# Bias lines read by position, compression in one stream of groups, key low parts on VectorE, eight token buffers, a new order of the work

**Trace summary.** One profiled execution on the slowest core, in us unless ns is written; L12 is line 12 of the kernel. 1 busy time (PEld: TensorE's weight loads), 2 busy tenths in 40 slices (PEclk: granted clock), 3 DMA queues, 4 the chain that ended last, 5 costly groups with the idle time before them and its releaser, 6 DMA issues.

```text
span 313.2 us, 5412 instructions; the slowest of 8 cores (298.1 to 313.2 us)
## 1 busy us (share of the span) xinstructions
PE 272.9 (87%) x1884; PEld 243.2 (78%) x1884; DVE 188.6 (60%) x403; ACT 178.8 (57%) x514; POOL 141.0 (45%) x181
## 2 busy tenths in 40 slices
PE   0269999999999999986888997995798999999966
PEld 0225799997778898975886997994688999779966
DVE  0275464514499994298848977693775266865231
ACT  3236598835389522547989967947853255553100
POOL 1211378960007940287744458797999102700000
PEclk9999999999999879999999997997995589999978
DMA  7992721543021400803430162999100004000001
GB/s 133 285 298 85 264 68 44 193 147 123 0 62 75 136 0 0 270 1 136 134 135 2 48 223 25 216 230 310 77 0 1 2 1 134 2 1 2 2 0 67
DMA packets 16838, 30.79 MB, mean 98 GB/s; under 512 B 1323, under 2 KB 13371, under 8 KB 15755
## 3 DMA queue, kind: packets, MB, share of 16 engines
q1 hardware_dynamic: 16812, 30.45, 32.0%
HBM read 29.75 MB, written 0.70 MB: 97 GB/s over the span
## 4 chain that ended last, share of the span: by engine, by line
PE 57%; ACT 12%; POOL 12%; DMA 6%; DVE 5%; issue 5%; SPq 2%; POOLq 0%; DVEq 0%; ACTq 0%
PE ps L1301 12%; PE ps L1454 9%; PE ps L1297 7%; PE ps L1428 5%; PE ps L1401 5%; PE ps L1356 4%; PE ps L1441 4%; DMA rel<-in_rel_bias 4%; PE ps L1240 3%; POOL ssq L652 3%; DMA w_raw<-in_w_chunks 2%; ACT w_high L779 2%; PE ps L1262 2%; POOL kw L731 2%; POOL w_low L684 2%
## 5 line engine op out<-in xcount | busy, mean ns | idle before, releaser
L684 POOL TENSOR_TENSOR w_low<-w_raw,w_high 128x512 fp32r<-128x512 f32 x40 | 53.1, 1326 | 30.7 <-ACT w_high L779 27.7
L1301 PE MATMUL ps<-w_high,ht_parts 128*128 128x256 f32 (+1 forms) x384 | 52.9, 293 | 1.3 <-ACT nat L839 1.3
L1301 PEld LDWEIGHTS ps<-w_high,ht_parts 128*128 128x128 f32 x384 | 48.9, 200 | 3.1 <-ACT nat L839 1.7
L1040 DVE TENSOR_SCALAR_CACHE_REDUCE selmask<-score,topk_state 128x1024 bf16<-128x1024 f32 x33 | 44.0, 1332 | 0.8
L971 ACT ACTIVATE attention<-attention,nmax 128x63 f32<-128x63 f32 (+4 forms) x22 | 16.0, 728 | 22.0 <-DVE nmax L1187 21.9
L1301 PE MATMUL ps<-w_low,ht_parts 128*128 128x256 f32 (+1 forms) x192 | 26.9, 284 | 0.0
L1301 PE MATMUL ps<-w_high,hq_parts 128*128 128x256 f32 (+1 forms) x160 | 21.7, 288 | 5.1 <-ACT nat L839 5.1
L766 ACT ACTIVATE junk<-ps 128x64 bf16<-128x64 f32 (+2 forms) x74 | 16.6, 243 | 15.4 <-PE ps L1301 15.0
L1301 PEld LDWEIGHTS ps<-w_high,hq_parts 128*128 128x128 f32 x160 | 19.9, 190 | 6.5 <-ACT nat L839 6.1
L1301 PEld LDWEIGHTS ps<-w_low,ht_parts 128*128 128x128 f32 x192 | 24.8, 196 | 0.0
L996 DVE SCALAR_TENSOR_TENSOR x_in<-x_in,cmp_buffers,g_bcast 128x1024 f32<-128x1024 f32 x9 | 12.3, 1370 | 19.8 <-POOL cmp_buffers L652 10.5
(11 more groups left out here) (178 smaller groups left out, 636.9 us busy)
## 6 DMA issues: line engine op xcount, KB each, us to landing
w_raw<-in_w_chunks SPq DMA_DIRECT2D x16, 1024.0 KB, 7.2
x_in<-in_x SPq DMA_DIRECT2D x8, 512.0 KB, 4.9
attention<-line_dram SPq DMA_DIRECT2D x8, 256.0 KB, 7.9
w<-in_w_cmp SPq DMA_DIRECT2D x1, 1024.0 KB, 5.8
wo_raw<-in_w_chunks SPq DMA_DIRECT2D x1, 1024.0 KB, 4.7
w_raw<-in_w_narrow SPq DMA_DIRECT2D x1, 896.0 KB, 12.6
attention<-line_dram SPq DMA_DIRECT2D x4, 192.0 KB, 7.5
g_bcast<-in_norm_g SPq DMA_DIRECT2D x1, 512.0 KB, 8.1
```

The source lines that it names most:

```text
L684: nc.gpsimd.tensor_tensor(lo.bitcast(F32R), raw, hi, ALU.subtract).then_inc(s_wlo_pool, 1)
L1040: link(nc.vector.tensor_scalar(selmask[:, :], score, at, start, op, ALU.add, accum_out=into))
L1301: last = mm(bank[:, 0:w.shape[1]], h.bitcast(F32R), w, start=begin, stop=end)
```

**Starting point.**

| | before |
|---|---|
| time, median of 2 (lowest to highest) | 315.38 us (314.07 to 316.68) |
| profiled execution | time 315.48 us, span 313.2 us on its slowest core |
| spans of the 8 cores | 298.1 to 313.2 us |
| mean granted TensorE clock of the cores | 0.939 to 0.977 |
| TensorE busy | 272.9 us, 87% |
| VectorE / ScalarE / GpSimd busy | 188.6 us (60%) / 178.8 us (57%) / 141.0 us (45%) |
| chain of waits | first product on it at 18.18 us, first attention product (line 1428) at 217.34 us |
| DMA | 30.79 MB, mean 98 GB/s |

**Task.**

```python
proj = rms_norm(x, norm_g) @ w_in     # x 1024 x 1024; q_a, c_kv, q_idx, k_idx, z_a, q_b, k_cmp, v_cmp, ...
# a T5 relative-position bias, by distance, on all attention logits
bias_a[t5_bucket(dist)], bias_b[t5_bucket(dist)]          # rel_bias is 32 x 16
def compress(k, pos_emb, w1, w2):     # blocks of 32 tokens, one begins every 16 tokens: 63 blocks
    idx = np.arange(n_c)[:, None] * CMP_STRIDE + np.arange(CMP_BLOCK)[None, :]
    blocks = k[:, idx] + pos_emb[None, None, :, None, :]
    blocks = blocks.transpose(0, 1, 3, 2, 4).reshape(B, n_c, N_KV_B, CMP_BLOCK * HEAD_DIM)
    return jax.nn.gelu(blocks @ w1) @ w2
# group A: the indexer picks 256 of the keys of each query, then attention over them
score = jnp.einsum('bqh,bqhs->bqs', wi, jax.nn.relu(dots));  _, sel = lax.top_k(score, k_top)
# group B: compressed, selected-block and window attention, mixed by sigmoid gates
x = x + concat(o_A * silu(z_A), o_B * silu(z_B)) @ w_out
```

**Modification.**

- The host side lays the values of the bias table out by position (`lines`), with the masked value where a distance is out of reach; strips are loaded from this input. The one-hot matrix, its products, and the way through `line_sb` and `line_dram` are gone. The identity matrix is an input of its own.
- The raw keys of the compression are stored as groups of 16 tokens. One product streams every group (and the position columns) once, against the weights of both halves of a block side by side; ScalarE copies the second half out, and a product with the identity adds it one group further.
- The low part of the key transposes is made by VectorE, from PSUM, where ScalarE made a copy and GpSimd subtracted.
- 8 token buffers for 4, and the loads in a slightly changed order.
- The list of events is written out, with the pieces of the weight splits and each search bit as events of their own, and the engines of some splits change (QI0 and QB0 low to VectorE, Z2 low to GpSimd). Small operands with one value per row are given as scalars.

```diff
-def one_hot(dist, reach=L):
-
-    out = np.zeros((N_BUCKETS + 1, dist.size), np.float32)
-    out[np.where((dist < 0) | (dist >= reach), N_BUCKETS, t5_bucket(dist)), np.arange(dist.size)] = 1.0
-    return out
+def bucket_or_masked(dist, reach=L):
+
+    return np.where((dist < 0) | (dist >= reach), N_BUCKETS, t5_bucket(dist))
 
...
+    masked = np.full((1, 2 * NH), NEG, np.float32)
+    lines = np.concatenate([a["rel_bias"], masked])[const["buckets"]].T
+    return {"small": np.ascontiguousarray(small), "cmp_small": np.ascontiguousarray(np.concatenate(w2 + pos, axis=1)),
+            "lines": np.ascontiguousarray(lines)}
...
+ORDER = """
+root.0 scale.0 sq.0 high.dve.SM root.1 low.pool.SM.0 low.pool.SM.1 root.2 low.pool.SM.2 low.pool.SM.3 sq.1 scale.1
+x.0 sq.2 root.3 gains scale.2 sq.3 x.1 sm.0 scale.3 x.2 scale.4 root.4 sq.4 sq.5 scale.5 x.3 root.5 sm.1 x.4
+norm.sm.0 high.act.QI0 sq.6 low.dve.QI0.0 root.6 root.7 sm.2 x.5 sq.7 norm.sm.1 high.act.QI1 low.dve.QI0.1 norm.sm.2
+scale.6 low.pool.QI1.0 scale.7 tr.sm.0 sm.3 low.pool.QI1.1 qi.0 root.8 tr.sm.1 x.6 sq.8 tr.sm.2 low.pool.QI1.2
+norm.sm.3 sm.4 low.pool.QI1.3 low.pool.KC.0 scale.8 tr.qi.0 x.7 sigmoid sm.5 high.act.KC norm.sm.4 x.8 qi.1
...
+high.act.KS low.pool.KS.2 score.4 score.5 score.6 score.7 search bit.30 high.act.QB0 kc.2 out.kc.1 bit.29 bit.28
+low.dve.QB0.0 low.pool.KS.3 pos out.kc.2 low.pool.QB1.0 kc.3 out.kc.3 ks.0 high.act.QB1 low.dve.QB0.1 up.0
+low.pool.QB1.1 bit.27 qb.0 low.pool.QB1.2 bit.26 bit.25 norm.ks.0 ks.1 high.dve.QA0 low.dve.QA0.0 low.dve.QA0.1
+bit.24 norm.up.0 bit.23 bit.22 cmp bit.21 low.pool.QB1.3 up.1 add norm.ks.1 bit.20 gate.0 ks.2 up.2 tr.up.0 cmpout
+bit.19 norm.up.1 norm.ks.2 qb.1 tr.ks.0 rows.qb.0 rows.qb.1 qa.0 norm.up.2 ks.3 tr.ks.2 tr.up.1 high.dve.QA1 up.3
...
-        N_XIN, X_AHEAD = 4, 2
-        x_in = [o[:, b * D:(b + 1) * D] for o in (o_x, o_x2) for b in range(2)]
+        N_XIN, X_AHEAD = 8, 2
+        x_in = [o[:, b * D:(b + 1) * D] for o in (o_x, o_x2) for b in range(2)] + [o_x3[:, b * D:(b + 1) * D] for b in range(4)]
...
                 sp.dma_start(g_bc, bass.AP(tensor=norm_g.tensor, offset=0, ap=[[0, P], [1, D]])).then_inc(s_gain_x, 16)
-                sp.dma_start(o_small[:, :], small).then_inc(s_small, 16)
                 load_x(1)
                 load_chunk(CH_SM)
-                sp.dma_start(oh, c_line).then_inc(s_oh, 16)
-                sp.dma_start(rel[0:N_BUCKETS, :], rel_bias).then_inc(s_oh, 16)
-                for n in range(2, N_XIN):
+                sp.dma_start(o_small[:, :], small).then_inc(s_small, 16)
+                for n in range(2, 4):
                     load_x(n)
                 load_chunk(CH_QI0)
-                for n in range(N_XIN, N_XIN + 3):
+                for n in range(4, 6):
                     load_x(n)
                 load_chunk(CH_QI1)
-                for n in range(N_XIN + 3, NT + 1):
+                for n in range(6, NT + 1):
                     load_x(n)
                 load_chunk(CH_KC)
                 sp.dma_start(causal, c_causal).then_inc(s_causal, 16)
                 sp.dma_start(o_cmp[:, 2 * NG * HD:2 * NG * HD + 2 * HD + 2 * JJ], cmp_small).then_inc(s_cmps, 16)
-
-                for n, (c, w) in enumerate(line_parts):
-                    sp.wait_ge(s_ta, act_read(("line", n)))
...
-                elif what == "tr" and n in low_no:
-
-                    pool.wait_ge(s_ta, act_read((what, n)))
-                    m = low_no[n]
-                    keys = key_dst(n)[HD:P]
-                    nc.gpsimd.tensor_tensor(keys.bitcast(F32R), low[HD:P, m % 2, :, 0:keys.shape[2]], keys,
-                                            ALU.subtract).then_inc(s_low, 1)
-                    pool.wait_ge(s_low, m + 1)
...
+                        tokens = bank[g * HD:(g + 1) * HD, :].rearrange("p (m j two) -> p j m two", j=JH, two=2)
+                        at = g * N_GRP + half * (N_GRP // 2)
+                        for two in range(2):
+                            last = nc.scalar.activation(kcT_raw[two * HD:(two + 1) * HD, v, :, at:at + N_GRP // 2],
+                                                        tokens[:, :, :, two], ACT.Copy)
...
-                    nc.scalar.activation(low[HD:P, m % 2, :, 0:w], src[HD:P], ACT.Copy, scale=gain[HD:P, g:g + 1])
                     last = nc.scalar.activation(dst.bitcast(F32R), src, ACT.Copy, scale=gain[:, g:g + 1])
...
+            def compress_second():
+                k = turn_of["compress", 0]
+                for v in range(2):
+                    act.wait_ge(s_tp, k + v + 1)
+                    nc.scalar.activation(kc_second[HD:P, v, :], turn_bank(k + v)[HD:P, 0:KC_W], ACT.Copy).then_inc(s_cme, 1)
...
+                elif unit in key_trs:
+                    g = {"kc": G_KC, "ks": G_KS, "kw": G_KW, "up": G_KA}[kind]
+                    keys = key_dst(unit)[HD:P]
+                    src = bank[HD:P, :].rearrange("p (m t) -> p m t", m=4)[:, 0:2, 0:keys.shape[2]]
+                    last = nc.vector.scalar_tensor_tensor(out=keys.bitcast(F32R), in0=src, scalar=gain[HD:P, g:g + 1],
...
+            def search_bit(bit):
+                count(ALU.is_ge, cur.bitcast(F32), cnt, nkth)
+
+                link(nc.vector.tensor_scalar(drop, cnt, 0.0, float(1 << bit), ALU.is_lt, ALU.mult))
+                if bit:
+                    link(nc.vector.tensor_scalar(cur, cur, drop, 1 << (bit - 1), ALU.bitwise_xor, ALU.bitwise_or))
+                else:
+                    link(nc.vector.tensor_scalar(cur, cur, drop, None, ALU.bitwise_xor))
...
-            def line(n):
-
-                if n == 0:
-                    pe.wait_ge(s_oh, 32)
-                    pe.wait_ge(s_ncst, 1)
-                k = turn_of["line", n]
-                turn_free(pe, k)
-                c, w = line_parts[n]
-                mm(turn_bank(k)[0:2 * NH, 0:w], rel[:, :], oh[:, c:c + w], start=True, stop=True).then_inc(s_tp, 1)
-
...
-                pe.wait_ge(s_cmps, 16)
+                pe.wait_ge(s_pos, 1)
                 pe.wait_ge(s_ue, out_no(("kc", 3)))
                 for v in range(2):
                     k = turn_of["compress", 0] + v
                     turn_free(pe, k)
-                    for j in range(JJ):
-                        mm(turn_bank(k)[0:HD, 256:257], w1[:, v, j, :], posT[:, v, j:j + 1], start=(j == 0),
-                           stop=(j == JJ - 1))
-                    for j in range(JJ):
-                        last = mm(turn_bank(k)[0:HD, 0:2 * N_C], w1[:, v, j, :],
-                                  kcT_raw[:, v, :, 2 * j:2 * j + CMP_STRIDE * (N_C - 1) + 1:CMP_STRIDE],
-                                  start=(j == 0), stop=(j == JJ - 1))
+                    for j in range(JH):
+                        last = mm(turn_bank(k)[:, 0:KC_W], w1[:, v, j, :], kcT_raw[:, v, j, :], start=(j == 0),
+                                  stop=(j == JH - 1), skip_group_check=True)
                     last.then_inc(s_tp, 1)
+
+            def compress_add():
+
+                for v in range(2):
+                    bank = turn_bank(turn_of["compress", 0] + v)
+                    pe.wait_ge(s_cme, v + 1)
+                    one = eye[HD:P, HD:P]
+                    mm(bank[0:HD, 0:NG * N_GRP].rearrange("p (g c) -> p g c", g=NG)[:, :, 0:N_C], one,
+                       kc_second[HD:P, v, 0:NG * N_GRP].rearrange("p (g c) -> p g c", g=NG)[:, :, 1:N_GRP],
+                       start=False, stop=False, skip_group_check=True)
+                    mm(bank[0:HD, KC_W - 2:KC_W - 1], one, kc_second[HD:P, v, KC_W - 1:KC_W], start=False, stop=True,
+                       skip_group_check=True).then_inc(s_cma, 1)
 
```

More of the change, by code:

```diff
@@ L123 @@
 SMALL = {}
-for _name, _n in (("eye", P), ("wup", 2 * NG * HD), ("gain", 7), ("rows", 1), ("seen", 1), ("bgate", 3 * NH)):
+for _name, _n in (("wup", 2 * NG * HD), ("gain", 7), ("rows", 1), ("seen", 1), ("bgate", 3 * NH)):
     SMALL[_name] = slice(sum(s.stop - s.start for s in SMALL.values()), sum(s.stop - s.start for s in SMALL.values()) + _n)
@@ new lines @@
+EVENTS = {"sq": "square_x", "root": "root_x", "scale": "scale_x", "x": "x", "norm": "norm", "tr": "tr", "out": "out",
+          "rest": "rest", "high": "high", "low": "low", "score": "score", "bit": "bit", "gate": "gate", "search": "search",
+          "select": "select", "sigmoid": "sigmoid", "pos": "pos", "cmp": "compress", "add": "compress_add",
+          "cmpout": "compress_out", "rows": "q_rows", "gains": "q_gains"}
+CHUNK_NAMES = "SM QI0 QI1 KC QB0 QB1 KS QA0 QA1 Z0 Z1 KW Z2 Z3 O0 O1 O2 O3".split()
@@ new lines, with hybrid_layer @@
+bit.10 norm.up.7 z.1 tr.ks.5 kw.0 bit.9 kw.1 bit.8 norm.kw.0 tr.up.7 bit.7 bit.6 tr.up.6 bit.5 high.act.Z2
+low.pool.Z2.0 tr.ks.7 high.act.Z3 bit.4 low.pool.Z2.1 low.pool.Z2.2 norm.kw.1 kw.2 tr.qa.1 bit.3 norm.kw.2 kw.3
+norm.kw.3 low.pool.Z2.3 bit.2 tr.kw.1 kw.4 low.pool.Z3.0 tr.qa.0 norm.kw.4 bit.1 bit.0 kw.5 low.pool.Z3.1 tr.kw.0
```

(89 more changed lines are left out.)

216 lines of the change are left out of this document (91 added, 125 removed).

**Effect.** The kernel now needs 9.3% less time.

The changed kernel takes 286.55 us (median of 11 runs, 285.36 to 304.24) where the kernel before, on the same chips, takes 316.5 us (median of 10). The ratio is 0.9073, with a 95% interval of 0.9033 to 0.9113: about 30 us, or 9.3%, faster.

The account below looks back on a forecast made before the run. The prediction took the kernel as bound by TensorE, busy 87% of the span. It summed 9 (start) + 10 (compression) + 4 (waits) = 23 us off 315.4, giving 292 us, range 283 to 302.

Parts of the forecast that it names:

- The change acts before the attention: Claim that the change takes effect only in the first 217 us, before the attention begins.
- The start: At the kernel's start: of 14.3 us of one-hot products and bias-table wait, 9 us saved, since loads must still come.
- The compression: Before the attention: 18.2 us of TensorE products become about 8 us, at 0.44 us per new product; 10 us saved.
- The waits for ScalarE and GpSimd: From 120 us to the attention: of 6.3 + 3.6 us, some 4 back by moving key low parts and single search bits.
- has room (60% busy): Before the attention: VectorE, 60% busy, can take the low parts of the keys from GpSimd.
- The strongest way to no gain: ScalarE busy 19.2 of 20 us from 160 to 180 us: TensorE waits, attention starts hardly sooner; about 311 us, no separate chance.

**Why the prediction was right in its number, and where it missed.**

The prediction was 292 us with a range of 283 to 302; 286.55 us were measured, 30 us less than the 316.5 us of the kernel before. The 30 us come from three parts of like size and one smaller: bias lines placed by position, 7.5 us when done alone; the compression in one stream, 10.7 us alone; small VectorE operations taken in a scalar form, 9.1 us alone; and 5 to 6 us for the key low parts on VectorE with the new order. The first three together, in the old order, took 24.6 us off. The main cause is thus the work taken from TensorE's queue, 7.5 + 10.7 = 18.2 us of 30, and next to it a form of instruction that the prediction never priced.

- **"The change acts before the attention": wrong, the step that failed.** A quarter to a third of the gain is inside the attention, by one line: the product of a softmax sum with its gate, 128 single values, 24 times. In the kernel before these took 134 to 1224 ns, 10.1 us in all, because a product of two tensors in SBUF, once begun, ended only when GpSimd's instruction under way (1.28 us) was done; with the gate as scalar operand they take 190 to 202 ns. The delays left TensorE a gap, after which its clock was granted at 0.50 for 14 to 17 us on the three slowest cores. With that one line changed alone the kernel took 307.62 us for 317.17 us, 7.7 us by the ratio, with an interval of 4 to 11 us. The groups of VectorE in the trace of before had shown it: such a product with a mean of 420 ns, beside a reciprocal of the same size at 157 ns.
- **The start, 9 expected of the 14.3 us of one-hot products and their wait: right in kind, somewhat large.** With the bias lines alone changed the kernel gained 7.5 us, with an interval of 5 to 10 us, and the scores of the indexer began 5.4 us sooner. The prediction named the loads of the start as what keeps the rest. What TensorE waits for in the traces is scaled tokens from VectorE, a wait that the prediction did not list: it grew from 10.7 to 16.4 us when the one-hot products no longer filled it. In the changed kernel, with eight token buffers and another order, the scores begin only 3.4 us sooner, so nothing shows that the buffers loosened the start.
- **The compression, 10 us expected: 13.3 us less on TensorE, 10.7 us off the time.** That the term came out near is luck, two errors that cancel. A new product was priced like an old one, at 0.44 us, and takes 0.23 us, so 3 us more left the queue than was thought; and the whole of it was taken to arrive, where alone in the old order about four fifths did. The old moving operand steps over 16 floats from column to column, the new one is contiguous. The halved price is not the clock. Two windows of the kernel before, in its second group of such products (us, busy time of TensorE, weight loads, VectorE, ScalarE, GpSimd, then the granted clock, DMA share and GB/s):

```profile
113.50:117.00 3.50, 3.50 (x19) 3.33 (x19) 3.29 (x9) 0.14 (x1) 0.01 (x1) 0.53 0.00 0
117.00:120.50 3.50, 3.50 (x18) 2.27 (x16) 3.29 (x9) 0.00 (x0) 0.00 (x0) 1.00 0.00 0
```

  At a clock of 0.53 there are 19 instructions in 3.5 us, at 1.00 there are 18, and 17 of each are the compression's. The new products do follow the clock. Two windows in their midst, from one core of the kernel with the compression alone changed:

```profile
107.00:108.50 1.50, 1.50 (x9) 1.50 (x8) 1.39 (x5) 0.29 (x1) 0.84 (x1) 0.50 0.28 98
110.00:111.50 1.50, 1.50 (x16) 1.50 (x15) 1.43 (x4) 0.91 (x4) 1.24 (x1) 1.00 0.00 0
```

  At 0.50 there are 9 instructions in 1.5 us, at 1.00 there are 16. The Trainium skill, "SBUF — State Buffer", section "Door 1: The DMA port swizzle", states a free step of at most 4 fp32; a step of 16 lies beyond it, and 0.44 for 0.23 us agrees. That the step alone does it is argued, not isolated in a run: the weights became wider in the same edit.
- **The waits for ScalarE and GpSimd, some 4 us expected back from moving the key low parts and from single bits: right in kind, small by a little (5 to 6 us net, for all that the first three parts leave).** With the key low parts alone put back on ScalarE and GpSimd, the changed kernel took 296.21 us, some 10 us more. The move had more worth than was thought, and more price. The waits of the projection units for ScalarE's norms fell from 6.3 to 0.2 us in the changed kernel, but that VectorE "has room (60% busy)" was read from a mean over the span. Between 118 and 204 us VectorE is now busy 80.55 of 86 us, and TensorE waits 11.1 us for it, at the end of the selection of the top 256.
- **The strongest way to no gain, that TensorE comes earlier only to wait: mostly did not happen.** The lines and the compression alone passed on 7.5 and 10.7 us in the old order. In the changed kernel a part of it did: the first attention product came 27.0 us sooner, the first softmax step 19.7 us.

The terms of the sum, 9 for the start, 10 for the compression and 4 for the waits, 23 us in all, met 7.5 + 10.7 + 5 or 6, about 23 to 24 us. The 7 us by which the gain of 30 us exceeds the 23 are the scalar forms, 9.1 us, less what the parts lose when they come together, 27.3 - 24.6 = 2.7 us. That this unpriced part still fell inside the range is owed to the range's width.

**What to carry to other kernels.**

Look among an engine's smallest instructions for a longest time far above the shortest: 1224 ns beside 134 ns for 128 values is a wait that no wait list shows (the idle time before these instructions is 0.0 us), and here a scalar operand took it away for one line of edit. When work is taken from a queue, ask what the queue would have waited for in that time (here about half of the 14.3 us of bias products and their wait was waited for again), and when work is moved to an engine, read its room from the stretch and not from the span. Where the slowest core sets the time, look at every core: a gap of 1.1 us stood on all eight, and the three on which 14 to 17 us at half the clock followed it were 6 to 8 us slower through the attention.

**What the runs showed of the hardware.**

- A VectorE product of two 128x1 tensors in SBUF that started under a GpSimd subtraction or a GpSimd copy ended with it to 0.02 us, in all ten cases of over 300 ns on the slowest core; the scalar form took 190 to 202 ns in all of its 24 instructions on every core, whether GpSimd was busy or not. With no GpSimd instruction beside it the tensor form is quicker (134 to 144 ns). A scalar form on 128x2 values did end with a GpSimd subtraction, after 0.69 us.
- The low part of a key with one input in PSUM, 64x256, took 486 to 510 ns in each of 24 instructions on VectorE, and 746, 747 and 1107 ns in the means of the three groups of eight on GpSimd in the kernel before.
- A float32 product with a moving operand that steps over 16 floats took as long at a granted clock of 0.53 as at 1.00 (17 such instructions in 3.5 us at either). The slow clock cost nothing there. With a contiguous operand, and weights twice as wide, it was 9 instructions in 1.5 us at 0.50 and 16 at 1.00.
- After TensorE had idled 1.36 us of a stretch of 5 us, the granted clock stayed at 0.50 for 17 us, nearly all of it full work. At the same place it did so for 14 us on two more of the eight cores, for some 3.4 us on three, and not at all on two, though the gap of 1.1 us was there as well. What decides between them was not isolated by a run of its own.
